# Windowed attention: turning the probabilities by products with a diagonal of reciprocals

**Profile.** The page is one execution under the profiler, slowest core; times in us unless marked ns, Lnnn a source line. Parts: engine busy times, 40 slices in busy tenths (PEclk is TensorE's granted clock), DMA queues, the critical chain, the costliest instruction groups (busy, mean ns, idle before and its releaser), DMA issues.

```text
span 1442.0 us, 20444 instructions
## 1 busy us (share of the span) xinstructions
PE 1325.0 (92%) x7331; PEld 1046.0 (73%) x7332; DVE 795.9 (55%) x1213; ACT 673.8 (47%) x1036; POOL 184.5 (13%) x153
## 2 busy tenths in 40 slices
PE   5978999897999999999988978869999999999997
PEld 2656767565888888888875546858788888888786
DVE  1555555445334242332354535358899999998543
ACT  3446565434222121111245545238677778776342
POOL 0003222300320303203102322000000000000000
PEclk9989999998999999999989989669999999999997
DMA  9404444461332243321213463448799999998410
GB/s 363 171 4 161 143 161 156 161 178 30 117 88 78 71 130 103 102 77 55 88 59 117 163 218 123 185 154 323 306 376 336 357 351 380 333 367 321 154 44 30
DMA packets 114593, 257.17 MB, mean 178 GB/s; under 512 B 7504, under 2 KB 81488, under 8 KB 101200
## 3 DMA queue, kind: packets, MB, share of 16 engines
q1 hardware_dynamic: 112816, 250.81, 49.2%
q0 software_dynamic: 1152, 4.19, 0.8%
q10 hardware_dynamic: 544, 1.05, 0.2%
HBM read 253.93 MB, written 2.10 MB: 178 GB/s over the span
## 4 chain that ended last, share of the span: by engine, by line
PE 81%; DVE 7%; DMA 5%; ACT 4%; issue 2%; POOL 1%; SPq 0%; ACTq 0%; DVEq 0%; POOLq 0%
PE bank L1646 78%; DMA ada_raw<-in_ada 2%; DMA first_w<-in_ada 1%; PE bank L1788 1%; DMA raw<-in_mla_w_dkv 1%; PE bank L2023 1%; PE bank L2162 1%; DVE sq L1139 1%; DVE mw_lo L1224 1%; DVE nmax L1207 1%; POOL gp L636 1%; PE bank L2128 1%; DVE h_lo L1132 1%; ACT w_hi L657 0%; DVE w_lo L1113 0%
## 5 line engine op out<-in xcount | busy, mean ns | idle before, releaser
L1483 DVE TENSOR_TENSOR m_lo<-m_raw,m_hi 128x1024 fp32r<-128x1024 f32 (+2 forms) x288 | 316.5, 1132 | 68.8 <-ACT m_hi L1002 66.0
L1002 ACT CAST m_hi<-m_raw 128x1024 fp32r<-128x1024 f32 (+2 forms) x288 | 276.2, 979 | 119.4 <-PE bank L1646 118.5
L1646 PE MATMUL bank<-m_hi,h_lo 128*128 128x512 f32 (+1 forms) x768 | 244.6, 384 | 8.0 <-issue 4.9
L1646 PE MATMUL bank<-h_hi,w_hi 128*128 128x512 f32 (+1 forms) x544 | 216.1, 397 | 16.7 <-DVE h_lo L1132 12.3
L1646 PE MATMUL bank<-h_lo,w_hi 128*128 128x512 f32 (+1 forms) x544 | 212.4, 390 | 0.0
L1646 PE MATMUL bank<-h_hi,w_lo 128*128 128x512 f32 (+2 forms) x544 | 206.8, 387 | 0.0
L1646 PEld LDWEIGHTS bank<-m_hi,h_lo 128*128 128x128 f32 x768 | 145.7, 191 | 32.3 <-issue 8.8
L1646 PEld LDWEIGHTS bank<-h_hi,w_hi 128*128 128x128 f32 x544 | 104.5, 192 | 46.1 <-issue 17.6
L1113 DVE TENSOR_TENSOR w_lo<-raw,w_hi 128x2048 fp32r<-128x2048 f32 (+4 forms) x49 | 112.6, 2303 | 44.5 <-ACT w_hi L878 33.3
L1646 PE MATMUL bank<-m_lo,h_lo 128*128 128x512 f32 (+1 forms) x336 | 128.4, 382 | 0.0
L1646 PEld LDWEIGHTS bank<-h_lo,w_hi 128*128 128x128 f32 x544 | 104.7, 192 | 22.6 <-issue 0.7
(11 more groups left out here) (259 smaller groups left out, 2258.2 us busy)
## 6 DMA issues: line engine op xcount, KB each, us to landing
m_raw<-in_moe SPq DMA_DIRECT2D x96, 1024.0 KB, 7.1
ada_raw<-in_ada SPq DMA_DIRECT2D x80, 512.0 KB, 4.7
m_raw<-in_moe SPq DMA_DIRECT2D x48, 768.0 KB, 5.8
raw<-in_ffn_w_gate_up SPq DMA_DIRECT2D x44, 512.0 KB, 4.9
first_w<-in_ada SPq DMA_DIRECT2D x8, 1024.0 KB, 16.5
mw_raw<-in_mla SPq DMA_DIRECT2D x8, 640.0 KB, 6.7
raw<-in_ffn_w_down SPq DMA_DIRECT2D x8, 576.0 KB, 4.5
raw<-in_ffn_w_down SPq DMA_DIRECT2D x12, 384.0 KB, 3.6
```

The source lines that it names most:

```text
L1002: act.copy(m_hi[:, slot, 0:size], m_raw[:, item % M_RAW, at:at + size]).then_inc(mo["w_hi"], 1)
L1483: dve.tensor_tensor(m_lo[:, slot, 0:size], m_raw[:, item % M_RAW, at:at + size], m_hi[:, slot, 0:size].bitcast(f32), ALU.subtract).then_in ...
L1646: return pe.matmul(out_, lhs, rhs, start=start, stop=stop, skip_group_check=True)
```

**Starting point.**

| What | Value |
|---|---|
| time, median of 3 runs | 1438.44 us (1435.4 to 1442.35) |
| profiled execution: its own time | 1445.27 us |
| profiled execution: span | 1442.0 us |
| TensorE busy | 1325.0 us, 92% |
| VectorE busy | 795.9 us, 55% |
| ScalarE busy | 673.8 us, 47% |
| POOL busy | 184.5 us, 13% |
| chain that ended last | TensorE 81%, VectorE 7%, DMA 5%, ScalarE 4%, POOL 1% |

**Computes.**

```python
def _softmax_attend(q, ks, vs, masks, sink):
    scores = []
    for k, m in zip(ks, masks):
        s = jnp.einsum('bqhgd,bkhd->bhgqk', q, k).astype(jnp.float32)
        if m is not None:
            s = jnp.where(m, s, NEG_INF)
        scores.append(s)
    ...
    p = jax.nn.softmax(jnp.concatenate(scores, axis=-1), axis=-1)
    out = 0
    off = 0
    for v, n in zip(vs, lens):
        out = out + jnp.einsum('bhgqk,bkhd->bqhgd', p[..., off:off + n].astype(v.dtype), v)
        off += n
    return out
```

**Change tried.** The reciprocal of each query's sum is put on the diagonal of a 128x128 matrix by VectorE. The turn is an fp32 product of the block of probabilities with that diagonal instead of a transposition, so it normalises as well. POOL's multiplication is gone. The diagonals have a ring of three buffers.

```diff
+        g_diag = place("g_diag", [P, 3, P])
...
-            for u in range(G_UNITS):
-                pool.wait_ge(g["rsum"], u + 1)
-                pool.tensor_tensor(gp[:, u % 3, :], gp[:, u % 3, :], rsum[:, u % 3, 0:1].to_broadcast([P, T]),
-                                   ALU.mult).then_inc(g["normed"], 1)
...
                 dve.reciprocal(rsum[:, u % 3, 0:1], mraw[:, u % 3, 1:2]).then_inc(g["rsum"], 1)
+                dve.wait_ge(g["rsum"], u + 1)
+                if u >= 3:
+                    dve.wait_ge(g["turned"], u - 2)
+                dve.tensor_scalar(g_diag[:, u % 3, :], ident[:, :], rsum[:, u % 3, 0:1], None, ALU.mult)\
+                   .then_inc(g["diag"], 1)
...
             def g_turn(u):
-                pe.wait_ge(g["normed"], u + 1)
+                pe.wait_ge(g["diag"], u + 1)
                 if u:
                     pe.wait_ge(g["p"], u)
                 else:
                     pe.wait_ge(s_v1, 1)
                 for b in range(4):
-                    last = pe.transpose(B[G_T][:, b * P:(b + 1) * P], gp[:, u % 3, b * P:(b + 1) * P], ident[:, :])
+                    last = mm(B[G_T][:, b * P:(b + 1) * P], gp[:, u % 3, b * P:(b + 1) * P], g_diag[:, u % 3, :], True,
+                              True)
                 last.then_inc(g["turned"], 1)
```

More of the change, by code:

```diff
@@ L391, in build @@
         g = {s: sem(f"gqa_{s}") for s in ("proj", "q_f32", "rot", "rope", "scores", "max", "nmax", "exp", "esink",
-                                          "sum", "rsum", "normed", "turned", "p", "pv", "o_hi", "o_lo")}
+                                          "sum", "rsum", "diag", "turned", "p", "pv", "o_hi", "o_lo")}
         s_lgp = sem("logits_done")
```

**Estimate beforehand.** Layer-1 attention was taken as in order and mostly busy on TensorE, which also bounds the expert layers behind. Turns +14, hidden -5, POOL waits -7 gave +2 us on 1438.4, about 1440.5 us, range 1431 to 1450.

**Outcome.** The edit hardly moved the run time (+0.39%).

| What | Before | After |
|---|---|---|
| time, median of 13 runs each | 1438.44 us (1434.58 to 1445.32) | 1444.8 us (1442.17 to 1445.68) |
| after to before | | 1.0039, 95% interval 1.0025 to 1.0054 |
| profiled execution, span | 1442.0 us | 1442.1 us |
| TensorE busy | 1325.0 us | 1334.0 us |
| VectorE busy | 795.9 us | 804.3 us |

The kernel became slower by 0.39%, 5.6 us of 1438.44 (the two medians lie 6.4 us apart). The two profiled spans hide it: the one of before was among the long executions (1445.27 us, with a granted clock of 0.952 over the span). So the attention stage is compared by itself, from the start of its first exponential to the end of the last product with the values. It took 118.7 us before and 125.0 us after.

The account below looks back on a forecast made before the run.

Parts of the forecast that it names:

- The price of a turn: TensorE, layer-1 attention: four more records with a weight load each cost 0.4 to 0.5 us per turn, 14 us in 32.
- What hides of it: TensorE, layer-1 attention: the wait for modulation weights and odd turns beside a softmax chain should hide about 5 us.
- The gain from POOL's removal: Layer-1 attention: only turns that wait for POOL gain; of 9.3 us of TensorE waits, 7 us come back.
- The added VectorE operation: VectorE, layer-1 attention: scaling a 128x128 identity takes an estimated 0.3 us, 32 times, and brings no new wait.
- eight waits shortened by 0.75 us each: Layer-1 attention: the chain from scores to turn was to get about 0.75 us shorter.
- POOL's pass: Between reciprocal and turn in layer-1 attention: 1.04 us, once 3.0 us, 38.8 us in all, which goes.
- The strongest way to a faster kernel: TensorE turns: fp32 products at half a transposition's 0.13 us step cost nothing more, 7 us stay, some 1431 us; faster 0.14.

**Why the prediction was right, and which step of it was not.**

The forecast was 1440.5 us with a range of 1431 to 1450 and 0.60 for a change within 0.5%; measured were 1444.8 us and +0.39%. The direction and the range held, the middle was about 4 us low. That the change stayed within 0.5% was in part luck: a gain of 7 us was counted that did not come, and about 3 us came back through the clock, which was no term of the forecast.

**The main cause** of the slowdown is that a plain fp32 product leaves two records with two weight loads where a transposition leaves one. Making only the turns two-record products, with POOL's multiplication kept, already gave 1.0037 (1.0016 to 1.0058) against 1.0039 for the whole change. The changed kernel with its turns made one-record transpositions again gave 1.0008 (0.9983 to 1.0032); it leaves the normalisation out and multiplies the values by 0.1, which keeps the number of experts over 128 tokens at one. The changed kernel with its product in fp32r, one record too, still gave 1.0026 (1.0003 to 1.0049), but at a mean granted clock of 0.950 against 0.957. Runs of the kernel before show 1.1 us for each 0.001 of clock, and set to the same clock by this (an estimate) the two kernels with two-record turns are about 8 us slower than before, the one with transpositions is level and the one with fp32r 2 us faster.

**The price of a turn** (the four blocks of one unit) was forecast as 0.4 to 0.5 us, 14 us in all. Measured from a turn's start to that of the products behind it: from 0.59 to 1.09 us before scores, 0.50 us, and 0.46 to 0.48 us before other products; 32 turns make 15 to 16 us. This term held. It is a step of about 0.125 us for each added record and load. An estimate from the page "TensorE: Matmul & The Clock Gate" of the Trainium skill, section on LDWEIGHTS, is 107 ns for loading 128 columns (columns over 1.2 GHz). In the trace a load's own record is longer, 195 ns in the changed turns and 144 ns in a transposition, and one overlaps the next; the added step of 125 ns is near the page's figure and above it. This fits a turn that goes at the pace of its weight loads, but no run here varied the columns of this product, so it is not shown. The page "FP8 and Floating Point Precision" of the Trainium skill, TensorE precision notes, counts four passes for true fp32. The trace has two records per block and a turn 1.85 times as long as with transpositions (1.09 to 0.59 us); how many passes one record holds no run here shows, and the price above is the measured one.

**What hides of it**, in waits that TensorE has anyway, was forecast as 5 us. With only the turns made two-record products, TensorE's idle time in the profiled attention stage of layer 1 went from 19.6 to 14.5 us, so 5 us were hidden. Between the changed kernel with one-record turns and the changed kernel itself it went from 20.5 to 13.4 us, 7 us. This term held.

**The gain from POOL's removal** was forecast as 7 us of the 9.3 us that TensorE waited for POOL. This is the step that failed: the gain was about nothing. With one-record turns and POOL's multiplication out, the kernel was level with before (1.0008), and the stage's idle time was 20.5 us against 19.6 us. With two-record turns, the kernel was as slow with POOL's multiplication (1.0037) as with the diagonal in its place (1.0039). Even with the diagonal left out as well it took 1.0036 (1.0018 to 1.0053). The added VectorE operation did take 0.29 us, as forecast at 0.3, and the wait for the turn's input fell from 9.3 to 6.0 us. But other waits took its place: 2.4 us for the rotated queries, whose addition stands on VectorE behind the diagonal and the next maximum, 2.1 us once for ScalarE's copy of the turned bank (1.0 before), and 1.6 us of issue (0.2 before), time in which TensorE waited for nothing that the profile shows. The forecast took the time waited for POOL as time to be had, and did not ask which input of the next step would come last once POOL's was early. Three of the eight waits, 5.2 of the 9.3 us, stood before scores whose rotated queries were ready only 0.1 us before they began; with the early turn these scores began 1.99 us after the reciprocal, against 1.92 or 1.93 us before. The size was too large by the forecast's own figures too: eight waits shortened by 0.75 us each give 6 us at most, and as two of the eight were only 0.27 and 0.50 us long, some 5.3 us. POOL's pass was taken as 1.04 us and once 3.0 us; in fact four more of the 32 took 1.94 us, though TensorE waited for none of those.

**The clock** was no term of the forecast. In the profiled stages the granted clock was 0.94 before and 0.97 after, so that TensorE's busy time grew by 12.5 us and not by 16. Over whole executions it was 0.957 in the 23 runs of before that stood beside one of the experiments and 0.959 in the 13 runs after. So about 3 of the 16 us came back in these two traces through fewer stretches at 1.2 GHz, and 0.002 to 0.003 of clock at 1.1 us for each 0.001 gives the same 3 us over whole executions. Why the clock is higher with the second records was not shown; single runs of the kernel before lie anywhere from 0.948 to 0.963.

**The strongest way to a faster kernel** that was named, fp32 records at half a transposition's step with the 7 us whole and some 1431 us, failed on both conditions: the step was 0.125 us and the 7 us were not there.

The sum as the traces of the stage have it: +16 for the second records, -3.5 by the clock (TensorE's busy time grew by 12.5 us), -7.1 hidden in idle time that was there, and +0.9 for the diagonal in place of POOL's multiplication. That is +6.3 us, the growth of the stage from 118.7 to 125.0 us in one trace each, beside +5.6 us by the timed ratio.

**What to carry to other kernels.**

Folding a scaling into a transposition was not free on TensorE with plain fp32 operands: it doubled the records and the weight loads, 16 us of work, and on an engine busy 84% of its stage (99.1 of 118.7 us) a good third of that showed in the end. Before counting the wait for an off-path engine as a gain, list the other inputs of the step that waits and of the step behind it, and when each is ready. Where data steer the work, as routing does, an experiment that leaves arithmetic out has to keep those decisions, or its total compares two different programs: here two such kernels were 50 us slower, because a second expert went over 128 tokens. And where kernels differ in granted clock, set their times beside their clocks before the ratio is read.

**What the hardware showed that was not expected.**

- The product in fp32r had the one record per block of a transposition, the same 0.66 us per turn and no more idle time (18.8 us in the stage's trace, against 18.7 and 20.5 us in the two traces with transpositions and the diagonal), but the stage ran at a granted clock of 0.85 against 0.94 and 0.96. Over whole executions the fp32r kernel had 0.950 (ten runs, none above 0.953), while the kernel with transpositions and the factor on the values had 0.956 (twelve runs, 0.948 to 0.962). It was 3.7 us slower than before by its ratio (0.26% of 1438) although its stage has no more records. In one place TensorE was idle for 1.18 us before the turn and 0.79 us before the scores, and the granted clock was 0.50 from 788 to 792 us; with transpositions it was idle for 0.86 and 0.79 us in the same place and the clock stayed at 1.00. Why the clock falls more there was not tried.
- POOL's multiplication lasted 1.04 us in 27 of 32 units. It lasted 1.94 us in four, each beside a VectorE subtraction of 128x1024 of 1.21 us that began 0.16 us before it, and 3.01 us once, beside one of 128x2048 of 2.27 us; only the last was waited for, 0.27 us. In the other direction, VectorE's addition for the rotated queries took 0.91 us where it overlapped POOL's multiplication, and 0.68 us with that gone.
